# Gate and up of two gated feed-forwards with their columns on the partitions, and pads that set the moving operands 192 bytes behind the stationary ones modulo 512

## The chip, the core and the metric

The kernel runs on one core of a Trainium2 chip: TensorE (PE) multiplies matrices, VectorE (DVE) and ScalarE (ACT) work element by element, GpSimd (POOL) does a few small things, SyncE (SP) issues the transfers of the weights. The metric is the time of one execution in device microseconds, as the median of several runs. The profile is of one execution of its own.

## The reference, cut to what matters

Three blocks stand one behind the other on 256 positions with 1024 features: a recurrent block and an attention block, each with a gated feed-forward, and then a block with two attentions and a feed-forward with squared relu. The change is about the two gated feed-forwards:

```python
D_FF = -(-8 * D_MODEL // (3 * 256)) * 256        # 2816

def rmsnorm(x, g):
    y = xf * lax.rsqrt(jnp.mean(xf * xf, axis=-1, keepdims=True) + EPS)
    return (y * g.astype(jnp.float32)).astype(x.dtype)

def swiglu(h, w_gu, w_down):
    u = h @ w_gu
    g, v = u[..., :D_FF], u[..., D_FF:]
    return (jax.nn.silu(g) * v) @ w_down

for layer in range(DEPTH):                       # DEPTH = 2
    ...
    h = h + swiglu(rmsnorm(h, norm_g[layer, 1]), ffn_w_gu[layer], ffn_w_down[layer])
```

## The kernel before

**Products.** Every matmul runs in fp32r, and every operand is split into a rounded high part and a low part (`whi`, `wlo` for weights, `xth`, `xtl` for activations with features on the partitions), so that a product takes three matmuls: high by high, high by low, low by high. A stationary operand is 128 x 128. The weights come in units of 1 MB (`units`, 2048 columns on 128 partitions): SP's queue brings a unit into one of four buffers `raw`, ACT rounds it into one of three `whi` (line 1347), DVE subtracts into `wlo` (line 1877) and signals `low_done`, PE uses it and signals `unit_used`, which frees the buffer. `split_ahead(key)` on ACT and DVE does that work up to two units ahead of the one named.

**Two forms of a projection.** In `piece` the positions are stationary (a tile of 128 of `xth`) and 512 columns of the weights move, so that the result has positions on the partitions. In `project_T` 128 columns of the weights are stationary and the 256 positions of `xth` move, so that the result has weight columns on the partitions: 48 matmuls of 256 columns for a unit, where `piece` takes 24 of 512. `accumulate` is the product with the second weight of a feed-forward, with 512 weight columns moving.

**A gated feed-forward** (`ffn`, f = 0 and 1) has 11 blocks of 256 hidden columns. A block is two units for gate and up (each with four of the eight chunks of features, 256 columns of gate beside 256 of up) and a unit for down. PE makes gate and up with `piece` for both tiles of positions in banks 4 and 5; ACT takes Silu of the gate, scaled by rstd, per tile; DVE multiplies by up and rstd (`h_made`). PE turns the four 128 x 128 pieces into bank 6 (`turn_h`, line 600) amid the next block's products; ACT rounds them into `hth`, DVE subtracts into `htl` (`h_split`), and PE adds down of block b - 1 behind gate and up of block b into banks 0 to 3. Behind the last block DVE adds the banks to `xres` (`add_half`), while PE turns quarters of the new `xres` for the next stage. The order of instructions on each engine is the order of the code; engines meet at semaphores alone.

**Other stages that use `project_T`** are the input of the recurrent block (12 units), `qa` (4 units) and `gates2` (8 units, in halves between the attention steps) of the third block, and the relu feed-forward (blocks 2 to 15); `branch` does the same for the second attention (96 matmuls with moving `xth`). The first two blocks of the relu feed-forward move the weights instead, from `whi` and from `ahead_hi`, with `xth` stationary. In the recurrent block the gates move `ch` and `cl`.

**Addresses.** Tensors lie one behind the other in the order of the `sb` calls. `whi`, `wlo`, `xres`, `xth` and `xtl` have 8192 bytes each on a partition and `hth`, `htl` 2048, all multiples of 512, so that they begin at the same place modulo 512. From the end of `work` to `ch` there are 32,448 bytes, which is 192 modulo 512; `mh` and `ahead_hi` begin 192 bytes behind `whi` modulo 512 as well. All the slices that a matmul takes of them begin at a multiple of 512 bytes.

Of the kernel before, what the change touches and what calls it, by code (L numbers as in the profile page):

```python
# [8 lines left out]
ACT = mybir.ActivationFunctionType  # L9
# [68 lines left out]
class Steps:  # L78
# [25 lines left out]
    "lam_log", "decay", "bias_halved", "exps", "sq_in", "sqrts", "scanned", "made", "p_round", "p_ready",  # L104

    "gate_up", "act_gate", "h_made", "h_turned", "h_round", "h_split",
# [17 lines left out]
def build(nc, a, out):  # L124
    with ExitStack() as top:
# [260 lines left out]
        TURN_BANK = (5, 7)  # L386
        SLAB2_BANKS = {8: (4, 5), 9: (2, 3), 10: (2, 3), 11: (2, 3)}
# [207 lines left out]
        def tensor_program(pe):  # L595
# [128 lines left out]
            def ffn(f, n, j, acc, turn_next):  # L724

                nb = n // FB
                g0 = (0, 11)[f]

                def turn_h(b):
                    s = b % 2  # L730
                    pe.wait_ge(sig["h_made"], 2 * (g0 + b) + 2)
                    if b:
                        pe.wait_ge(sig["h_split"], g0 + b)
                    else:
                        pe.wait_ge(sig["in_lo"], 16 * j + 8)
                    for t in range(NT):
                        for c in range(2):
                            m = tr(banks[6][:, S * c + P * t:S * c + P * (t + 1)],
                                   work[:, 2 + s, S * t + P * c:S * t + P * (c + 1)])
                    m.then_inc(sig["h_turned"], 1)  # L740

                for b in range(nb + 1):
                    if b < nb:
                        for hf in range(2):
                            hi, lo = take(("gu", f, b, hf))
                            for t in range(NT):
                                if hf == 0 and b:
                                    pe.wait_ge(sig["h_made"], 2 * (g0 + b - 1) + t + 1)
                                m = piece(banks[4 + t][:, :], t, hf, hi, lo, xth, xtl, 512,
                                          j if b == 0 else None, opening(j, acc) if b == 0 else None)  # L750
                                if t == 1:
                                    m.then_inc(sig["unit_used"], 1)
                                elif hf == 1:
                                    m.then_inc(sig["gate_up"], 1)
                                elif b:
                                    turn_h(b - 1)
                    if b:
                        hi, lo = take(("down", f, b - 1))
                        pe.wait_ge(sig["h_split"], g0 + b)
                        aside = {nb - 1: lambda: turn_h(nb - 1), nb: turn_next}.get(b)  # L760
                        accumulate((1, 3)[f], hi, lo, hth[(b - 1) % 2], htl[(b - 1) % 2], 0, b == 1, b == nb, aside)

            def ffn_relu(n):
# [16 lines left out]
                def turn_h(b):  # L780

                    pe.wait_ge(sig["h_made"], 2 * g0 + b + 1)
# [12 lines left out]
                for b in range(2, nb):  # L795
                    hi, lo = take(("gate", 2, b))
                    pe.wait_ge(sig["act_gate"], 2 * g0 + b - 1)
# [350 lines left out]
            for u4 in range(4):  # L1148
                hi, lo = take(("qa", u4))
                project_T(hi, lo, QK_BANK[u4], xth, xtl).then_inc(sig["unit_used"], 1)  # L1150
                if u4 == 0:
                    pe.wait_ge(sig["half_set"], 2)
                    pe.wait_ge(sig["spread"], 1)
# [175 lines left out]
        def scalar_program(act):  # L1329
# [65 lines left out]
            def ffn(f, n, j, aside=None):  # L1395
                nb = n // FB
                g0 = (0, 11)[f]
                for b in range(nb + 1):
                    s = b % 2
                    if b < nb:  # L1400
                        split_ahead(("gu", f, b, 0))
                        if b == 0:
                            act.wait_ge(sig["rstd_done"], 2 + j + 1)
                        else:
                            split_ahead(("gu", f, b, 1))
                        for t in range(NT):
                            if t == 0:
                                act.wait_ge(sig["gate_up"], g0 + b + 1)
                            else:
                                act.wait_ge(sig["unit_used"], U[("gu", f, b, 1)] + 1)  # L1410
                            if b >= 2:
                                act.wait_ge(sig["h_made"], 2 * (g0 + b - 2) + t + 1)
                            fn(work[:, s, S * t:S * (t + 1)], banks[4 + t][:, 0:FB], ACT.Silu,
                               scale=rstd[:, t:t + 1]).then_inc(sig["act_gate"], 1)
                        if b == 0:
                            split_ahead(("gu", f, b, 1))
                    if b:
# [1345 lines left out]
```

## Time and profile before

| | before |
|---|---|
| median of 3 runs | 1131.43 us |
| lowest and highest run | 1130.02 and 1137.0 us |
| the profiled execution's own time | 1131.98 us |
| its span, first to last instruction | 1130.2 us |
| mean granted clock of TensorE | 0.991 |
| PE busy | 1086.7 us, 96% |
| DVE busy | 708.4 us, 63% |
| ACT busy | 574.3 us, 51% |

The time of an execution is the span and 1.8 us around it. Busy times of PE overlap: a matmul's record lasts longer than the distance to the next one's start, so that paces are read from starts. A group of instructions is named by line, engine, operation and its tensors, written first and read behind the arrow, the moving operand of a matmul ahead of the stationary one.

### The profile page before, as it was taken

Reading aid. Unit: us, or ns where it says so; the run is one execution under the profiler, and the core shown is the slowest. Engines: PE = TensorE matmul, PEld = TensorE weight load, DVE = VectorE, ACT = ScalarE, POOL = GpSimd, SP = SyncE. Lnnn points to the kernel's source line nnn. Section 1 sums busy time; section 2 is a strip of 40 time slices with the busy share of each in tenths; the row PEclk is TensorE's granted clock in tenths of the full one; section 3 lists DMA queues with packets and bytes.
Section 4 is the critical chain, followed back from the end, with each engine's and each line's share of the span. In section 5 each row is a group of like instructions: output and inputs, shape, how many; then the busy total and the mean of one; then the engine's idle time right before and its main releaser. Section 6 shows DMA issues by size and latency. Waiting matters only on the chain.

```text
span 1130.2 us, 15598 instructions
## 1 busy us (share of the span) xinstructions
PE 1086.7 (96%) x6326; PEld 948.3 (84%) x6326; DVE 708.4 (63%) x935; ACT 574.3 (51%) x819; POOL 32.3 (3%) x46
## 2 busy tenths in 40 slices
PE   6999899999999899998999999999999998999997
PEld 5998688888888899776888888898799878899996
DVE  6877764544558765775565455475667586555556
ACT  5899563443456454654544354454455343444441
POOL 1100010000000000000100000000000100000000
PEclk9999999999999899999999999999999999999999
DMA  6654556556544665001484654654343454655541
GB/s 208 203 160 156 161 182 224 178 161 220 186 149 150 170 222 192 1 1 39 140 285 162 221 184 160 216 175 160 117 145 113 166 193 142 210 192 182 193 139 37
DMA packets 128502, 183.50 MB, mean 162 GB/s; under 512 B 7680, under 2 KB 104128, under 8 KB 128304
## 3 DMA queue, kind: packets, MB, share of 16 engines
q1 hardware_dynamic: 126912, 178.08, 48.5%
q0 software_dynamic: 1232, 4.08, 1.3%
q8 instruction: 50, 0.82, 0.3%
q10 hardware_dynamic: 288, 0.36, 0.1%
q14 instruction: 20, 0.16, 0.0%
HBM read 181.45 MB, written 1.05 MB: 161 GB/s over the span
## 4 chain that ended last, share of the span: by engine, by line
PE 84%; DVE 6%; ACT 6%; issue 2%; DMA 0%; POOL 0%; DVEq 0%; ACTq 0%
PE bank L597 80%; PE bank L600 4%; ACT whi L1347 2%; ACT L1334 2%; DVE wlo L1877 1%; DVE xres L1883 1%; ACT work L1334 1%; DVE xc L1883 1%; DVE bn L2664 0%; ACT ii L1334 0%; ACT rr L1334 0%; DMA xres<-in_x 0%; DVE xtl L1877 0%; DVE ob L1877 0%; ACT xc L1334 0%
## 5 line engine op out<-in xcount | busy, mean ns | idle before, releaser
L1877 DVE TENSOR_TENSOR wlo<-raw,whi 128x2048 fp32r<-128x2048 f32 (+2 forms) x173 | 389.6, 2257 | 169.7 <-ACT whi L1347 168.1
L1347 ACT CAST whi<-raw 128x2048 fp32r<-128x2048 f32 (+4 forms) x172 | 323.2, 1885 | 93.2 <-PE bank L597 93.2
L597 PE MATMUL bank<-whi,xth 128*128 128x512 f32 (+2 forms) x528 | 206.8, 395 | 5.6 <-DVE xtl L1877 5.6
L597 PE MATMUL bank<-wlo,xth 128*128 128x512 f32 (+2 forms) x528 | 202.0, 386 | 0.0
L597 PE MATMUL bank<-xth,whi 128*128 128x256 f32 x640 | 183.0, 288 | 4.9 <-DVE wlo L1877 2.8
L597 PE MATMUL bank<-xtl,whi 128*128 128x256 f32 x640 | 180.9, 285 | 0.0
L597 PE MATMUL bank<-xth,wlo 128*128 128x256 f32 x640 | 179.2, 284 | 0.0
L597 PE MATMUL bank<-whi,xtl 128*128 128x512 f32 (+2 forms) x528 | 143.6, 386 | 0.0
L597 PEld LDWEIGHTS bank<-xth,whi 128*128 128x128 f32 x640 | 122.9, 193 | 8.1 <-DVE wlo L1877 3.4
L597 PEld LDWEIGHTS bank<-xtl,whi 128*128 128x128 f32 x640 | 122.9, 193 | 0.6
L597 PEld LDWEIGHTS bank<-whi,xth 128*128 128x128 f32 x528 | 99.5, 189 | 27.8 <-issue 8.7
L597 PEld LDWEIGHTS bank<-xth,wlo 128*128 128x128 f32 x640 | 122.0, 192 | 0.0
L597 PEld LDWEIGHTS bank<-whi,xtl 128*128 128x128 f32 x528 | 99.0, 188 | 19.6
L597 PEld LDWEIGHTS bank<-wlo,xth 128*128 128x128 f32 x528 | 99.7, 189 | 18.5
L1334 ACT ACTIVATE pb<-bank,nm 128x128 f32<-128x128 f32 (+1 forms) x96 | 39.9, 421 | 70.6 <-DVE nm L2556 31.9
L1425 ACT CAST hth<-bank 128x512 fp32r<-128x512 f32 x22 | 12.9, 587 | 107.6 <-PE bank L600 107.6
L1877 DVE TENSOR_TENSOR htl<-bank,hth 128x512 fp32r<-128x512 f32 x24 | 16.6, 690 | 77.0 <-ACT hth L1425 77.0
L597 PE MATMUL bank<-whi,hth 128*128 128x512 f32 (+1 forms) x192 | 60.4, 382 | 0.0
L597 PE MATMUL bank<-whi,htl 128*128 128x512 f32 (+1 forms) x192 | 60.0, 380 | 0.0
L597 PE MATMUL bank<-wlo,hth 128*128 128x512 f32 (+1 forms) x192 | 60.0, 380 | 0.0
L597 PE MATMUL bank<-whi,mh 128*128 128x512 f32 x160 | 52.4, 393 | 2.0 <-DVE wlo L1877 2.0
L1334 ACT ACTIVATE work<-bank,rstd 128x256 f32<-128x256 f32 (+1 forms) x46 | 22.3, 486 | 60.3 <-PE bank L597 60.2
(273 smaller groups left out, 1542.8 us busy)
## 6 DMA issues: line engine op xcount, KB each, us to landing
raw<-in_ffn_w_gu SPq DMA_DIRECT2D x88, 512.0 KB, 5.0
raw<-in_w_ff SPq DMA_DIRECT2D x32, 1024.0 KB, 5.4
raw<-in_ffn_w_down SPq DMA_DIRECT2D x22, 1024.0 KB, 4.9
raw<-in_w_in SPq DMA_DIRECT2D x20, 1024.0 KB, 5.1
raw<-in_a_w_in SPq DMA_DIRECT2D x12, 1024.0 KB, 6.7
raw<-in_b_w_q SPq DMA_DIRECT2D x8, 792.0 KB, 5.8
raw<-in_a_w_out SPq DMA_DIRECT2D x6, 1024.0 KB, 4.9
raw<-in_kv_w SPq DMA_DIRECT2D x6, 1024.0 KB, 5.2
```

The costliest lines, as they stand in the source:

```text
L597: return pe.matmul(out_, lhs, rhs, start=start, stop=stop, skip_group_check=True)
L600: return pe.transpose(out_, x, ident[0:n, 0:n])
L1334: return act.activation(out_, x, func, bias=bias, scale=scale, accum_out=accum)
L1347: act.copy(hi_of(u)[0:np_, 0:n], raw[u % N_RAW][0:np_, 0:n]).then_inc(sig["rounded"], 1)
L1425: act.copy(flat(hth[s][:, :, :]), banks[6][:, :]).then_inc(sig["h_round"], 1)
L1877: return dve.tensor_tensor(out_, x, y, op)
L1883: return dve.scalar_tensor_tensor(out_, x, s, y, op0, op1)
```

## The change

From block 1 on, the two units of a block are gate (all eight chunks of features, 256 columns) and up in the same form, made with `project_T` in two pairs of banks (5 and 7 for gate, 6 and 4 for up). The result has hidden columns on the partitions, as down wants it, and is not turned. The factor rstd is then one per column, not per partition: PE spreads it over the partitions with one product of `ones` and a diagonal that DVE makes (`spread_root`), ACT copies it into `rep`, DVE scales the gate by it (`gate_scaled`), ACT takes Silu in SBUF, and DVE multiplies by up. Up's own factor is left out there and applied when `add_half` adds the sum to `xres`. Block 0 stays in the old form and is turned once. Four tensors of padding (`x_pad` 192 bytes, `h_pad` 320, `m_pad` 320, `ahead_pad` 384) move `xth` and `xtl` to 192 bytes behind `whi` modulo 512, `hth` back to the place of `whi`, `mh` to the place of `whi`, and `ahead_hi` to 192 behind `xth`.

```diff
+        sb("x_pad", [P, 48], F32)
         xth = sb("xth", [P, KD, S], F32R)
         xtl = sb("xtl", [P, KD, S], F32R)
+        sb("h_pad", [P, 80], F32)
         hth = [sb(f"hth{i}", [P, 2, S], F32R) for i in range(2)]
...
+        sb("m_pad", [P, 80], F32, ph)
         mh = sb("mh", [P, KD, S], F32R, ph)
...
+        sb("ahead_pad", [P, 96], F32, ph)
         ahead_hi = sb("ahead_hi", [P, UNIT], F32R, ph)
...
-                        U[("gu", f, b, hf)] = len(units)
-                        units.append(("pair", (up, 4 * hf, FB * b, n)))
+                        if b == 0:
+                            U[("gu", f, b, hf)] = len(units)
+                            units.append(("pair", (up, 4 * hf, FB * b, n)))
+                        else:
+                            add_w(("gu", f, b, hf), rows(up, 0, KD, n * hf + FB * b, FB))
...
+        GATE_BANK, UP_BANK = (5, 7), (6, 4)
...
             def ffn(f, n, j, acc, turn_next):
...
+                mm(banks[6][:, 0:S], ones[:, :], rot_tmp[:, 0, 0:S], True, True).then_inc(sig["rep"], 1)
+                for b in range(1, nb + 1):
                     if b < nb:
+                        hi, lo = take(("gu", f, b, 0))
+                        if b >= 3:
+                            pe.wait_ge(sig["gate_scaled"], 10 * f + b - 2)
...
+                        project_T(hi, lo, GATE_BANK[b % 2], xth, xtl).then_inc(sig["unit_used"], 1)
+                        if b == 1:
...
+                                    m = tr(banks[6][:, S * c + P * t:S * c + P * (t + 1)],
+                                           work[:, 2, S * t + P * c:S * t + P * (c + 1)])
+                            m.then_inc(sig["h_turned"], 1)
+                        hi, lo = take(("gu", f, b, 1))
...
+                        project_T(hi, lo, UP_BANK[b % 2], xth, xtl).then_inc(sig["unit_used"], 1)
+                    hi, lo = take(("down", f, b - 1))
+                    pe.wait_ge(sig["h_split"], g0 + b)
+                    accumulate((1, 3)[f], hi, lo, hth[(b - 1) % 2], htl[(b - 1) % 2], 0, b == 1, b == nb,
+                               turn_next if b == nb else None)
...
             def ffn(f, n, j, aside=None):
...
+                        split_ahead(("gu", f, b, 0))
+                        act.wait_ge(sig["gate_scaled"], 10 * f + b)
+                        fn(work[:, s, :], work[:, s, :], ACT.Silu).then_inc(sig["act_gate"], 1)
+                        split_ahead(("gu", f, b, 1))
+                    split_ahead(("down", f, b - 1))
...
+                        act.copy(flat(hth[s][:, :, :]), work[:, 2 + s, :]).then_inc(sig["h_round"], 1)
...
             def add_half(i, t, n, alpha=None):
...
+                if i in (1, 3):
+                    return stt(x, banks[b][:, :], rstd[:, t:t + 1], x, ALU.mult, ALU.add)
...
             def ffn(f, n, j, aside=None):
...
+                        dve.wait_ge(sig["unit_used"], U[("gu", f, b, 0)] + 1)
+                        tt(work[:, s, :].rearrange("p (c q) -> p c q", c=2),
+                           banks[GATE_BANK[s]][:, :].rearrange("p (c q) -> p c q", c=2),
+                           rep[:, None, :].to_broadcast([P, 2, S]), ALU.mult).then_inc(sig["gate_scaled"], 1)
+                        split_ahead(("gu", f, b, 1))
+                        dve.wait_ge(sig["act_gate"], m0 + b + 2)
+                        dve.wait_ge(sig["unit_used"], U[("gu", f, b, 1)] + 1)
+                        tt(work[:, 2 + s, :], work[:, s, :], banks[UP_BANK[s]][:, :],
+                           ALU.mult).then_inc(sig["h_made"], 1)
+                    split_ahead(("down", f, b - 1), 1 if b == nb else 2)
```

How the instructions stand now. On PE, in the first feed-forward, this is where block 0's result is turned, before: the four transposes (line 600) stand behind the first tile of block 1's first unit (`whi0`).

```order
L597 MATMUL bank4<-whi0,xth 128x512
L597 MATMUL bank4<-wlo0,xth 128x512
L597 MATMUL bank4<-whi0,xtl 128x512 x4
L600 MATMUL bank6<-cst,work 128x128 x4
L597 MATMUL bank5<-whi0,xth 128x512
```

At the same place on PE now: the end of block 0, the product that spreads rstd, and the start of block 1's gate.

```order
L608 MATMUL bank5<-whi2,xth 128x512
L608 MATMUL bank5<-wlo2,xth 128x512
L608 MATMUL bank5<-whi2,xtl 128x512 x4
L608 MATMUL bank6<-rot_tmp,ones 128x256
L608 MATMUL bank7<-xth,whi0 128x256
L608 MATMUL bank7<-xtl,whi0 128x256
```

Some 40 rows further on PE now: the end of block 1's gate, the transposes of block 0, and the start of block 1's up.

```order
L608 MATMUL bank7<-xth,whi0 128x256
L608 MATMUL bank7<-xtl,whi0 128x256
L608 MATMUL bank7<-xth,wlo0 128x256
L611 MATMUL bank6<-cst,work 128x128 x4
L608 MATMUL bank4<-xth,whi1 128x256
```

The operands have changed their parts (`xth` moves, `whi` stands), and the transposes stand once in a feed-forward where they stood in every block.

On DVE, in the first feed-forward from block 0's multiplications (`work<-bank4,...`) to the low part of block 1's `htl1`, before:

```order
L1883 SCALAR_TENSOR_TENSOR work<-bank4,rstd,work 128x256
L1883 SCALAR_TENSOR_TENSOR work<-bank5,rstd,work 128x256
L1877 TENSOR_TENSOR wlo1<-raw1,whi1 128x2048
L1877 TENSOR_TENSOR htl0<-bank6,hth0 128x512
L1877 TENSOR_TENSOR wlo2<-raw2,whi2 128x2048
L1877 TENSOR_TENSOR wlo0<-raw3,whi0 128x2048
L1883 SCALAR_TENSOR_TENSOR work<-bank4,rstd,work 128x256
L1883 SCALAR_TENSOR_TENSOR work<-bank5,rstd,work 128x256
L1877 TENSOR_TENSOR wlo1<-raw0,whi1 128x2048
L1877 TENSOR_TENSOR htl1<-bank6,hth1 128x512
```

The same stretch of DVE now:

```order
L1895 TENSOR_TENSOR work<-work,bank4 128x256
L1895 TENSOR_TENSOR work<-work,bank5 128x256
L1895 TENSOR_TENSOR wlo1<-raw1,whi1 128x2048
L1895 TENSOR_TENSOR htl0<-bank6,hth0 128x512
L1895 TENSOR_TENSOR wlo2<-raw2,whi2 128x2048
L1895 TENSOR_TENSOR work<-bank7,rep 128x512
L1895 TENSOR_TENSOR wlo0<-raw3,whi0 128x2048
L1895 TENSOR_TENSOR work<-work,bank4 128x512
L1895 TENSOR_TENSOR wlo1<-raw0,whi1 128x2048
L1895 TENSOR_TENSOR htl1<-work,hth1 128x512
```

The scaling of the gate (`work<-bank7,rep`) has come between the two splits that stood together (`wlo2`, `wlo0`), and the product with up stands behind the second of them.

On ACT, from block 0's Silu to block 1's `hth1`, before:

```order
L1334 ACTIVATE work<-bank5,rstd 128x256
L1347 CAST whi1<-raw1 128x2048
L1425 CAST hth0<-bank6 128x512
L1347 CAST whi2<-raw2 128x2048
L1347 CAST whi0<-raw3 128x2048
L1334 ACTIVATE work<-bank4,rstd 128x256
L1334 ACTIVATE work<-bank5,rstd 128x256
L1347 CAST whi1<-raw0 128x2048
L1425 CAST hth1<-bank6 128x512
```

The same stretch of ACT now:

```order
L1351 ACTIVATE work<-bank5,rstd 128x256
L1425 COPY rep<-bank6 128x256
L1364 CAST whi1<-raw1 128x2048
L1428 CAST hth0<-bank6 128x512
L1364 CAST whi2<-raw2 128x2048
L1351 ACTIVATE work<-work 128x512
L1364 CAST whi0<-raw3 128x2048
L1364 CAST whi1<-raw0 128x2048
L1443 CAST hth1<-work 128x512
```

The rounding of the next block's gate (`whi0<-raw3`) now stands behind this block's Silu, which waits for DVE's scaling; before, it stood ahead of it.

## Rows read from the trace of the kernel before

**Rows 1.** The page, part 1: busy us, share of the span, instructions.
```profile
PE 1086.7 (96%) x6326; PEld 948.3 (84%) x6326; DVE 708.4 (63%) x935; ACT 574.3 (51%) x819; POOL 32.3 (3%) x46
```
**Rows 2.** The page, part 4: the chain that ended last, by engine.
```profile
PE 84%; DVE 6%; ACT 6%; issue 2%; DMA 0%; POOL 0%; DVEq 0%; ACTq 0%
```
**Rows 3.** Timeline of PE, one gated block: start us, us, engine, line, operation, operands.
```profile
294.84 0.39 PE L597 MATMUL bank<-whi,xth 128*128 128x512 f32 x1
...
306.19 0.61 PE L597 MATMUL bank<-whi,hth 128*128 128x512 f32 x2
...
311.63 0.39 PE L597 MATMUL bank<-whi,xth 128*128 128x512 f32 x1
```
**Rows 4.** Timeline of PE, one block of the relu feed-forward.
```profile
971.07 0.62 PE L597 MATMUL bank<-whi,mh 128*128 128x512 f32 x2
...
976.56 0.28 PE L597 MATMUL bank<-xth,whi 128*128 128x256 f32 x1
...
982.32 0.62 PE L597 MATMUL bank<-whi,mh 128*128 128x512 f32 x2
```
**Rows 5.** Timeline of PE, recurrent gates, and the projection behind them.
```profile
38.89 0.29 PE L597 MATMUL bank<-ch,whi 128*128 128x256 f32 x1
...
43.67 0.28 PE L597 MATMUL bank<-xth,whi 128*128 128x256 f32 x1
```
**Rows 6.** Timeline of PE, first two relu blocks, second tile.
```profile
949.40 0.28 PE L597 MATMUL bank<-whi,xth 128*128 128x256 f32 x1
...
949.76 0.29 PE L597 MATMUL bank<-ahead_hi,xth 128*128 128x256 f32 x1
...
952.50 0.60 PE L600 MATMUL bank<-cst,work 128*128 128x128 f32 x4
```
**Rows 7.** Groups of PE by shape: count | busy us, mean ns | idle before.
```profile
L597 PE MATMUL bank<-whi,xth 128*128 128x512 f32 x496 | 196.7, 401 | 2.6 <-DVE xtl L1877 2.6
...
L597 PE MATMUL bank<-xth,whi 128*128 128x256 f32 x640 | 183.0, 288 | 4.9 <-DVE wlo L1877 2.8 <-DVE gT L1877 0.8 <-DVE xtl L1877 0.7
```
**Rows 8.** The chain in order of time, pieces: start us, us, what.
```profile
14.76 24.31 PE bank L597 x192
39.09 0.60 ACT xb L1477
...
741.21 30.77 PE bank L597 x226
...
866.72 4.22 PE bank L597 x34
...
878.83 0.70 DVE sub_stat L2592
...
894.40 28.51 PE bank L597 x192
```
**Rows 9.** Timeline of PE, the product that spreads rstd in the third block.
```profile
754.11 0.59 PE L597 MATMUL bank<-rot_tmp,ones 128*128 128x256 f32 x2
...
754.66 0.28 PE L597 MATMUL bank<-xtl,whi 128*128 128x256 f32 x1
```
**Rows 10.** Groups of DVE and ACT by shape, columns as in rows 7.
```profile
L1877 DVE TENSOR_TENSOR wlo<-raw,whi 128x2048 fp32r<-128x2048 f32 x155 | 354.6, 2292 | 155.1 <-ACT whi L1347 153.9
L1883 DVE SCALAR_TENSOR_TENSOR work<-bank,rstd,work 128x256 f32<-128x256 f32 x44 | 21.2, 482 | 26.7 <-ACT work L1334 26.7
...
L1877 DVE TENSOR_TENSOR htl<-bank,hth 128x512 fp32r<-128x512 f32 x24 | 16.6, 690 | 77.0 <-ACT hth L1425 77.0
...
L1347 ACT CAST whi<-raw 128x2048 fp32r<-128x2048 f32 x154 | 293.9, 1914 | 81.5 <-PE bank L597 81.5
...
L1334 ACT ACTIVATE work<-bank,rstd 128x256 f32<-128x256 f32 x44 | 21.0, 476 | 60.3 <-PE bank L597 60.2
...
L1425 ACT CAST hth<-bank 128x512 fp32r<-128x512 f32 x22 | 12.9, 587 | 107.6 <-PE bank L600 107.6
...
L1334 ACT ACTIVATE work<-bank 128x512 f32<-128x512 f32 x16 | 9.6, 600 | 50.9 <-PE bank L597 50.9
```

More of the change, by code:

```diff
@@ L742, in ffn @@
-                for b in range(nb + 1):
-                    if b < nb:
-                        for hf in range(2):
-                            hi, lo = take(("gu", f, b, hf))
-                            for t in range(NT):
[L747 to L761, printed above, removed]
@@ new lines, in ffn @@
+                g0, m0 = 11 * f, 12 * f
+                for hf in range(2):
+                    hi, lo = take(("gu", f, 0, hf))
+                    for t in range(NT):
+                        m = piece(banks[4 + t][:, :], t, hf, hi, lo, xth, xtl, 512, j, opening(j, acc))
+                        if t == 1:
+                            m.then_inc(sig["unit_used"], 1)
+                        elif hf == 1:
+                            m.then_inc(sig["gate_up"], 1)
+                pe.wait_ge(sig["half_set"], 2)
@@ L1396, in ffn @@
                 nb = n // FB
-                g0 = (0, 11)[f]
-                for b in range(nb + 1):
+                g0, m0 = 11 * f, 12 * f
+                split_ahead(("gu", f, 0, 0))
+                act.wait_ge(sig["rstd_done"], 2 + j + 1)
+                for t in range(NT):
+                    if t == 0:
+                        act.wait_ge(sig["gate_up"], f + 1)
+                    else:
+                        act.wait_ge(sig["unit_used"], U[("gu", f, 0, 1)] + 1)
+                    fn(work[:, 0, S * t:S * (t + 1)], banks[4 + t][:, 0:FB], ACT.Silu,
+                       scale=rstd[:, t:t + 1]).then_inc(sig["act_gate"], 1)
+                act.wait_ge(sig["rep"], f + 1)
+                act.copy(rep[:, :], banks[6][:, 0:S]).then_inc(sig["rep_read"], 1)
+                split_ahead(("gu", f, 0, 1))
+                act.wait_ge(sig["h_turned"], f + 1)
+                act.copy(flat(hth[0][:, :, :]), banks[6][:, :]).then_inc(sig["h_round"], 1)
+                for b in range(1, nb + 1):
                     s = b % 2
@@ L1401, in ffn @@
                         split_ahead(("gu", f, b, 0))
[L1402 to L1417, printed above, removed]
-                        split_ahead(("down", f, b - 1))
-                        if aside is not None:
-                            next(aside, None)
+                        act.wait_ge(sig["gate_scaled"], 10 * f + b)
+                        fn(work[:, s, :], work[:, s, :], ACT.Silu).then_inc(sig["act_gate"], 1)
+                        split_ahead(("gu", f, b, 1))
+                    split_ahead(("down", f, b - 1))
+                    if aside is not None:
+                        next(aside, None)
                     if b < nb:
-                        act.wait_ge(sig["h_turned"], g0 + b + 1)
+                        act.wait_ge(sig["h_made"], m0 + b + 2)
                         if b >= 2:
                             act.wait_ge(sig["unit_used"], U[("down", f, b - 2)] + 1)
-                        act.copy(flat(hth[s][:, :, :]), banks[6][:, :]).then_inc(sig["h_round"], 1)
+                        act.copy(flat(hth[s][:, :, :]), work[:, 2 + s, :]).then_inc(sig["h_round"], 1)
             def ffn_relu(n):
@@ L1910, in first_norm, with spread_root @@
                        ALU.mult).then_inc(sig["zn_dve"], 1)
+            def spread_root():
+                tt(rot_tmp[:, 0, 0:S].rearrange("p (t q) -> p t q", t=NT), ident[:, None, :].to_broadcast([P, NT, P]),
+                   rstd[:, 0:NT, None].to_broadcast([P, NT, P]), ALU.mult).then_inc(sig["spread"], 1)
             def split_quarter(j, g, hi, lo, gain, signals, at0):
```

88 lines of the change are left out of this document (42 added, 46 removed).

## The prediction

> **What bounds the kernel now.** I read the busy shares first: TensorE (PE) is busy for 96% of the span [rows 1], and the chain of work that ended last lies on it for 84% [rows 2]. So I price PE's stream, and then ask where the chain leaves PE, since a faster PE buys nothing there.
>
> PE's records overlap, so I take the pace of a matmul from start to start. A block of the first feed-forward has 48 matmuls of 512 columns for gate and up with four transposes among them, from 294.84 to 306.19 (11.35 us), then 24 for down until 311.63: 5.44 us, 226.7 ns each [rows 3]. 48 x 226.7 ns is 10.88 us, so the four transposes, with the slower matmul behind them, cost 11.35 - 10.88 = 0.47 us.
>
> A projection with 256 moving columns is in the last feed-forward: 48 matmuls from 976.56 to 982.32, 5.76 us, 120.0 ns each [rows 4]. Let d be the moving operand's address minus the stationary one's, modulo 512 bytes. In that stream d is 0. The recurrent gates have d = 192, the same width, the same weight buffers as stationary operands and the same order of three products: 42 matmuls from 38.89 to 43.67, 113.8 ns each [rows 5]. A second pair lies side by side in one stage, with the same stationary operand: moving whi at d = 0 goes at 0.12 us (949.40 to 949.76 for three), moving ahead_hi at d = 192 takes 2.74 us for 24, 114.2 ns [rows 6]. So for 256 columns I read 120 ns at d = 0 and 114 ns at d = 192, for two pairs of tensors and in both roles. For 512 columns it is weaker: 226.7 ns at d = 0 [rows 3], 5.49 us for 24, 228.8 ns, at d = 320 [rows 4].
>
> The Trainium skill speaks against reading this as an address effect: its page "SBUF — State Buffer", section "Who interferes with whom", gives PE two independent read ports, one for the moving and one for the stationary operand, and says that PE never waits on anyone. By it the pad would be worth nothing, and the sum would be that of rival C below. The pairs of [rows 5, 6] disagree with it here.
>
> **The change part by part.**
> *The pads.* They change d for: every projection with moving xth (0 to 192), the 512-column products with stationary xth (0 to 320), those with stationary mh (320 to 0). Down keeps d = 0, and the gates and ahead keep 192. There are 3 x 640 matmuls with moving xth [rows 7]. I count those during which PE carries the chain: the first four units (192, one piece of 24.31 us); then the chain goes to ACT and DVE [rows 8], so the other 384 of the recurrent block count nothing (at most 384 x 6.2 ns = 2.4 us); qa, 192; of the 16 half units of the second gates, the 14 ahead of 878.83, where the chain goes to the norm of o_b, so 14 x 24 = 336; branch b, 96 [rows 8]; the relu feed-forward, 14 x 48 = 672 [rows 4]. That is 1488, worth 1.488 x (120.0 - p) us at a pace of p ns. With p = 113.8: 9.2 us.
> The 512-column matmuls: 480 with stationary mh gain 2.1 ns, 528 with xth outside the changed blocks (496 x 3 less 40 units x 24 [rows 7]) lose 2.1: net -0.1 us. The 48 matmuls of 256 columns at the relu's start come to d = 320, of which no row of that width is clean; between 113.8 and 120 they move 0.3 us, taken as nothing.
>
> *Blocks 1 to 10 of the two feed-forwards.* Each trades 48 x 226.7 ns and four transposes (11.35 us) for 96 matmuls at p. Block 0's four transposes move but stay; block 10's, which stood in a down, go as block 0's come. New is one matmul that spreads rstd over the partitions: the same one in the later stage goes from 754.11 to the second matmul after it at 754.66, 0.55 us where 0.12 is usual, 0.43 us [rows 9]. Per feed-forward the gain is 10 x (11.35 - 0.096p) - 0.43 us: with p = 113.8, 10 x 0.425 - 0.43 = 3.8 us, for two 7.6. So turning the product round gains nothing in itself (96 x 113.8 = 10.92 against 10.88); what is won is the transposes, and only at the better pace.
>
> *Vector and scalar work.* Per block DVE swaps two multiplies of 482 ns for two of 512 columns at about 690 (nearest row: the subtraction from a bank, 690), ACT two Silu of 476 for one of about 600 [rows 10]. Both have room: DVE's three splits and three small ones are 3 x 2.29 + 3 x 0.69 = 8.9 us in a block of 16.4. What can cost is the order. The gate's end now starts scale (DVE 0.69), Silu (ACT 0.60), rounding of the next block's gate weights (ACT 1.91), their low part (DVE 2.29): 5.5 us, before the next gate, which comes after up and down, 5.46 + 5.44 = 10.9 us later. So 5 us to spare, in every block but one. In block 1 ACT first copies h (0.59) behind the transposes and then rounds down 0 (1.91), DVE 2.29: 0.47 + 0.59 + 1.91 + 2.29 = 5.3 us after the gate's end, where PE wants it at 0.47 + 5.46 = 5.9. Behind that the four steps above, 5.3 + 5.5 = 10.8, against 5.9 + 5.44 = 11.4. With some 0.1 us for each hand-over it just fits. The last block is as near: up's end, rounding 1.91, low part 2.29, low part of h 0.69, 4.9 against 5.44. Three near misses in each of two feed-forwards: nothing to 0.5 us each, together I take 0.3.
> The final addition now scales by rstd on its way, one instruction as before, and the gate's product had that factor until now: nothing. The new spread on DVE (256 columns, at most the 482 ns of [rows 10]) stands ahead of a split; DVE waits 155.1 us for ACT ahead of 155 splits [rows 10], 1 us each, which covers it, and that split is wanted by PE only at the end of block 0.
>
> *Transfers.* A gate or up unit comes as one transfer of 1 MB in place of two of 0.5, with the same rows of 1 KB in memory. ACT's rounding waits 81.5 us for PE and for no transfer [rows 10], so a transfer has to come later by more than such a wait (81.5 / 154, half a microsecond) before it costs; taken as nothing.
>
> **Sum.** 9.2 - 0.1 + 7.6 - 0.3 = 16.4 us. The profiled execution took 1131.98 us for a span of 1130.2, 0.55 above the median of the runs, 1131.43. Against the median: 1131.43 - 16.4 = 1115.0 us. As a formula, the gain is 1.488 x (120.0 - p) + 2 x (113.5 - 0.43 - 0.96p) - 0.4 = 404.3 - 3.408p: each ns of pace is worth 3.4 us, and the change breaks even at 118.6 ns.
>
> **The rivals.**
> *A, the forecast*: p between 113.4 (half the 226.7 of [rows 3]) and 115 (as far above the 114.2 of [rows 6] as that is above 113.4): 1113.6 to 1119.0, less what the recurrent block may give, up to 2.4, so 1111 to 1119.
> *B, the new chain in the blocks is late.* Place: the first gate after a down, block by block. For it: four hand-overs between DVE and ACT where there were two. Against: 5 us of room outside blocks 0, 1 and 10. Each us late in all 18 inner hand-overs costs 18 us, so 0.9 us late would undo the change; likelier is 1 us at each of the six near places: 1115 + 6 = 1121 us.
> *C, the pace stays at 120 ns*, because the faster rows come from something other than d. Then the pads give nothing, and 96 matmuls take 11.52 us against 11.35 with transposes: 404.3 - 3.408 x 120 = -4.7 us: 1136.1 us, slower than before. It decides from a pace of 118.6 on. Against it stand the two pairs of [rows 5, 6]. This is the case that the Trainium skill's page "SBUF — State Buffer" ("Who interferes with whom") describes with its separate ports.
> *D, the pads pay only where PE runs alone.* In the recurrent block, qa, the second gates and branch b the neighbours on ACT and DVE take back what PE gains: 816 x 6.2 ns = 5.1 us less: 1120 us. The chain speaks against it for qa and branch b, less clearly among the attention steps.
>
> **How the numbers follow.** A 0.72, B 0.11, C 0.08, D 0.09. The range 1111 to 1121 holds A and D and half of B. A measurement here tells about 1% from no change, 1120.1 and 1142.7 being the bounds. Faster: A, nearly all of whose range lies under 1120.1, 0.70, with half of B and D each, 0.10: 0.80. Slower: only a B that is late by well over 1 us in every block, 0.03. The rest, 0.17, is within 1%.
>
> **What would show it.** Right: starts 113 to 115 ns apart in the relu's and the changed blocks' projections, 10.9 us for the two of a block, a block of 16.4 us where 16.8 were; the relu block at 10.9 us in place of 11.25; no idle time of PE ahead of a gate in blocks 3 to 10. The pads are wrong if those starts stay at 120 ns; the order is wrong if PE waits there for wlo or gate_scaled; D is right if the pace is 114 and qa and the gates' stage end no sooner. I would be most wrong if the d of the gates and of ahead were a coincidence.

## The result, and the profile after

The changed kernel takes 1124.31 us (median of 5 runs, 1124.14 to 1124.65) beside 1132.94 us for the kernel before in the same batch: a ratio of 0.9923, with a 95% interval of 0.9900 to 0.9947. The forecast was 1115.0 us, 1111 to 1121. About half of the expected 16.4 us came: 8.6 us by the medians, and 7.6 us in the profiled executions, whose span went from 1130.2 to 1122.6 us. Part of that is the granted clock of TensorE: all five runs of the changed kernel had 0.994, while the kernel before took 1130.2 to 1131.0 us in later runs at 0.994 or 0.995 and 1135.6 to 1137.2 us in those at 0.986. At a like clock some 6 us are left for the change.

The page of the changed kernel, part 1 (before: [rows 1]):

```profile
PE 1075.5 (96%) x7210; PEld 977.0 (87%) x7210; DVE 716.4 (64%) x937; ACT 566.8 (50%) x801; POOL 32.2 (3%) x46
```

PE is busy for 96% of the span, as before. Its timeline over block 3 of the first feed-forward (before: [rows 3]; columns as there) shows gate and up, down, and the next gate:

```profile
192.39 0.28 PE L608 MATMUL bank<-xth,whi 128*128 128x256 f32 x1
192.51 0.28 PE L608 MATMUL bank<-xtl,whi 128*128 128x256 f32 x1
192.62 0.28 PE L608 MATMUL bank<-xth,wlo 128*128 128x256 f32 x1
...
203.70 0.39 PE L608 MATMUL bank<-whi,hth 128*128 128x512 f32 x1
...
209.14 0.28 PE L608 MATMUL bank<-xth,whi 128*128 128x256 f32 x1
```

The 96 projections take 11.31 us, 117.8 ns each, where 113.8 were forecast. The block is 16.75 us long, after 16.79 before. No matmul among them waits. A block of the relu feed-forward (before: [rows 4]):

```profile
959.70 0.28 PE L608 MATMUL bank<-xth,whi 128*128 128x256 f32 x1
...
965.36 0.39 PE L608 MATMUL bank<-whi,mh 128*128 128x512 f32 x1
...
970.80 0.28 PE L608 MATMUL bank<-xth,whi 128*128 128x256 f32 x1
```

Again 117.8 ns (5.66 us for 48, after 5.76). Down takes 5.44 us where it took 5.49, as forecast for `mh` at d = 0. The group of the projections' first products (before: the second line of [rows 7], idle 4.9 us):

```profile
L608 PE MATMUL bank<-xth,whi 128*128 128x256 f32 x1280 | 360.1, 282 | 5.3 <-DVE wlo L1895 2.9 <-DVE gT L1895 0.9 <-DVE xtl L1895 0.7
```

Twice as many of them wait 0.4 us more in all, so no new wait took the gain. Yet in the same trace the forecast's pace is there too, in the stage of branch b, behind the product with `hth` (d = 0):

```profile
900.48 0.28 PE L608 MATMUL bank<-hth,wlo 128*128 128x256 f32 x1
900.60 0.29 PE L608 MATMUL bank<-xth,whi 128*128 128x256 f32 x1
...
906.05 0.39 PE L608 MATMUL bank<-whi,mh 128*128 128x512 f32 x1
```

48 matmuls in 5.45 us, 113.5 ns, with the same tensors at the same distance. And a stream that was fast before [rows 6] is now slow, after `xth` moved and the stream ahead of it came to d = 320:

```profile
944.33 0.28 PE L608 MATMUL bank<-whi,xtl 128*128 128x256 f32 x1
944.44 0.28 PE L608 MATMUL bank<-ahead_hi,xth 128*128 128x256 f32 x1
...
947.27 0.27 PE L611 MATMUL bank<-cst,work 128*128 128x128 f32 x1
```

24 matmuls in 2.83 us, 117.9 ns, against 114.2 before, with d = 192 both times. So a stream at d = 192 holds one of two paces, 113.3 or 117.8 ns, from its first few matmuls until it ends or a break interrupts it. Where the gain came in, from the start times of the same instructions in both traces:

| stretch | us gained | forecast |
|---|---|---|
| start and first four units (PE begins 0.2 us earlier) | 1.1 | 1.2 |
| rest of the recurrent block, its output, block 0 | 0.7 | 0 |
| first feed-forward, blocks 1 to 10 | 0.7 | 3.8 |
| attention block, block 0 | 0.1 | 0 |
| second feed-forward, blocks 1 to 10 | 0.7 | 3.8 |
| `qa` | 1.0 | 1.2 |
| attention steps with `gates2`, up to o_b's norm | 0.9 | 2.1 |
| branch b | 0.4 | 0.6 |
| merge, norm, start of the relu feed-forward | -0.4 | 0 |
| relu feed-forward from block 2 | 2.3 | 4.2 |

The 0.7 us of the second row are not the pads' either. In the trace before the granted clock is 0.50 (1.2 in place of 2.4 GHz) from 102.0 to 105.4 us and from 129.3 to 132.7; in the changed kernel's it is 1.00 all through that stretch. PE had waited 1.86 us for `wlo` just ahead of the first drop, and 2.12 us at the same place in the changed kernel, where no drop followed. From the end of the first four units to the first product of 512 columns with `xth` it takes 109.1 us before and 108.3 after. Three kernels below that have the pads, and whose traces show both drops of the clock, take 108.8 to 109.3 us (two matmuls cut, a transpose, one matmul cut); the new form alone, without pads and with both drops, takes 108.8.

### The profile page after: what moved, and what is told of

Same layout as the page of the kernel before. It is cut to its first block, busy times and chain, and to the rows that moved or that the text cites. A ratio compares the mean times of both kernels' runs of the same rounds, so it can differ in the third digit from the quotient of the medians.

```text
span 1122.6 us, 17256 instructions
## 1 busy us (share of the span) xinstructions
PE 1075.5 (96%) x7210; PEld 977.0 (87%) x7210; DVE 716.4 (64%) x937; ACT 566.8 (50%) x801; POOL 32.2 (3%) x46
## 4 chain that ended last, share of the span: by engine, by line
PE 58%; DVE 6%; ACT 1%; issue 1%; POOL 0%; DVEq 0%; ACTq 0%
PE bank L608 55%; PE bank L611 3%; DVE wlo L1895 2%; DVE xres L1901 1%; ACT whi L1364 1%; DVE work L1895 1%; DVE work L1901 0%; DVE bn L2699 0%; DVE xtl L1895 0%; DVE ob L1895 0%; DVE o L1895 0%; DVE bank L1895 0%; POOL sub_stat L595 0%; DVE pT L2419 0%; DVE ml L1901 0%
## 5 line engine op out<-in xcount | busy, mean ns | idle before, releaser
L608 PE MATMUL bank<-xth,whi 128*128 128x256 f32 x1280 | 360.1, 282 | 5.3 <-DVE wlo L1895 2.9
L608 PE MATMUL bank<-xtl,whi 128*128 128x256 f32 x1280 | 357.3, 280 | 0.0
L608 PE MATMUL bank<-xth,wlo 128*128 128x256 f32 x1280 | 355.5, 280 | 0.0
L608 PEld LDWEIGHTS bank<-xth,whi 128*128 128x128 f32 x1280 | 240.6, 189 | 9.1 <-issue 3.6
L608 PEld LDWEIGHTS bank<-xth,wlo 128*128 128x128 f32 x1280 | 242.8, 191 | 0.0
L608 PEld LDWEIGHTS bank<-xtl,whi 128*128 128x128 f32 x1280 | 240.7, 189 | 1.3
L608 PE MATMUL bank<-whi,xth 128*128 128x512 f32 (+2 forms) x208 | 80.1, 395 | 5.7 <-DVE xtl L1895 5.7
L608 PE MATMUL bank<-wlo,xth 128*128 128x512 f32 (+2 forms) x208 | 77.4, 382 | 0.0
L608 PE MATMUL bank<-whi,xtl 128*128 128x512 f32 (+2 forms) x208 | 58.1, 383 | 0.0
L608 PEld LDWEIGHTS bank<-whi,xth 128*128 128x128 f32 x208 | 39.3, 190 | 15.5 <-issue 8.3
```

The source lines that it names most:

```text
L608: return pe.matmul(out_, lhs, rhs, start=start, stop=stop, skip_group_check=True)
```

## The experiments

The first theory behind the surprise, "entry": which of the two paces a stream takes is set by what it follows. Its rivals: the splits and transfers beside these stages hold PE back ("traffic"), their banks or weight buffers do ("buffers"), or another distance would have been fast everywhere ("distance"). Ratios are to the kernel before in the same batch.

**Two matmuls cut in halves ahead of each stream.** In `accumulate`, where a gate follows:

```diff
                             for n in ns:
-                                m = mm(banks[2 * t + n][:, :], xl, wh[:, j, 512 * n:512 * n + 512], False, en)
+                                for c in range(0, 512, 256 if halved and (t, j) == (1, 1) else 512):
+                                    w = 256 if halved and (t, j) == (1, 1) else 512
+                                    m = mm(banks[2 * t + n][:, c:c + w], xl, wh[:, j, 512 * n + c:512 * n + c + w],
+                                           False, en)
...
```

> The changed kernel, with one edit: in every down product that stands ahead of a gate of 256 columns (18 in the gated feed-forwards, 13 in the relu one) the last two matmuls of 512 columns are cut into four of 256, which have d = 0. No work is added, and transfers, splits and the vector work stay. Theory 'entry': a stream at d = 192 has two steady paces, 113.3 and 117.8 ns, and which one it takes is set by what it follows, 512-column products giving the slow one and 256-column ones at d = 0 the fast one (as the gates2 unit at 900.60 of the changed kernel's trace does). It expects 113.3 ns in the projections of blocks 2 to 10 and of the relu blocks from 3 on: 96 x 4.5 ns = 0.43 us less in each of 18 blocks and 48 x 4.5 = 0.22 in 13, less 0.03 us each for two cut matmuls (240 ns in place of 227, twice): 18 x 0.40 + 13 x 0.19 = 9.7 us, 1114.6 us. Rival 'traffic': the splits and transfers beside these stages hold PE at 117.8. It expects 117.8 to stay and 31 x 0.03 = 0.9 us more, 1125.2 us. Rival 'buffers': these banks or weight buffers are slow; it expects the same 1125.2 us.

Measured: 1114.62 us (1113.43 to 1117.21), ratio 0.9846 (0.9820 to 0.9872). The timeline of PE, the cut matmuls, the stream behind them, and the next one:

```profile
209.62 0.64 PE L608 MATMUL bank<-whi,htl 128*128 128x256 f32 x4
210.10 0.29 PE L608 MATMUL bank<-xth,whi 128*128 128x256 f32 x1
...
221.00 0.39 PE L608 MATMUL bank<-whi,hth 128*128 128x512 f32 x1
...
226.47 0.29 PE L608 MATMUL bank<-xth,whi 128*128 128x256 f32 x1
```

10.90 us for 96, 113.5 ns, and so in all 18 blocks; the block is 16.37 us long. The relu's streams take 5.46 us. The products, transfers, splits, banks and weight buffers are those of the changed kernel, so "traffic" and "buffers" fall.

**A transpose ahead of each stream.**

```diff
+                        if b >= 2:
+                            tr(banks[GATE_BANK[b % 2]][:, 0:P], ident)
                         project_T(hi, lo, GATE_BANK[b % 2], xth, xtl).then_inc(sig["unit_used"], 1)
...
```

> The changed kernel, with one transpose of the identity (128 columns) ahead of every gate behind a down, in the same 31 places, into a part of the bank that the gate's first matmul overwrites. Theory 'entry', in the form that any break with 512-column products is enough: in the changed kernel's trace streams behind transposes run at 113.3 ns. One transpose is 0.11 us, and up to 0.11 more may pass until the next matmul starts: 18 x (0.43 - 0.11 to 0.22) + 13 x (0.22 - 0.11 to 0.22) = 3.8 to 7.2 us less, 1117 to 1120.5 us, pace 113.3. If only a run of 256-column matmuls sets the fast pace, 117.8 stays and the transposes cost 31 x 0.11 to 0.22: 3.4 to 6.8 us more, 1127.7 to 1131 us. Rivals 'traffic' and 'buffers' expect the latter too.

Measured: 1125.32 us (1120.19 to 1127.6), ratio 0.9928 (0.9901 to 0.9955). This median is no better than the changed kernel's, but it is one of runs at a lower clock: the two runs at 0.994 and 0.996 took 1120.2 and 1120.5 us, some 4 us less than the changed kernel at 0.994, and the four at 0.987 to 0.989 took 1125.0 to 1127.6. So the paces have to tell, and neither expectation holds: the timeline has both, block 4 slow and block 5 fast.

```profile
209.19 0.27 PE L611 MATMUL bank<-cst 128*128 128x128 f32 x1
209.21 0.36 PE L608 MATMUL bank<-xth,whi 128*128 128x256 f32 x1
...
220.60 0.39 PE L608 MATMUL bank<-whi,hth 128*128 128x512 f32 x1
...
226.08 0.37 PE L608 MATMUL bank<-xth,whi 128*128 128x256 f32 x1
...
237.06 0.63 PE L608 MATMUL bank<-whi,hth 128*128 128x512 f32 x2
```

11.39 us, then 10.98, though each begins with the same 0.2 us between its first two starts. From block 4 on the two alternate, ten of 18 being fast. A break lets a stream go either way; why they alternate stays open.

**The pads alone**, on the kernel before (its `ffn` unchanged):

```diff
+        sb("x_pad", [P, 48], F32)
         xth = sb("xth", [P, KD, S], F32R)
         xtl = sb("xtl", [P, KD, S], F32R)
+        sb("h_pad", [P, 80], F32)
...
+        sb("m_pad", [P, 80], F32, ph)
...
+        sb("ahead_pad", [P, 96], F32, ph)
```

> The kernel before with the pads alone (xth 192 bytes behind whi, mh at its place, ahead_hi 192 behind xth), and the feed-forwards in the old form. From the two traces the changed kernel gained 7.6 us, of which 0.5 to 0.6 us in each feed-forward's blocks, so that all else brought 6.4 us. In the old form the 960 products of 512 columns in blocks 1 to 10 now have d = 320. If they stay near 226.7 ns, the pads alone bring 6 to 6.5 us, 1125 to 1126.5 us by the medians; if they go at the 230 ns of block 0 in the changed kernel, they lose 960 x 3.3 ns = 3.2 us again: 1128.5 to 1129.5 us. The prediction's own steps had 9.1 us for this part, 1123 to 1124 us. Rival 'no address effect': nothing, 1132.5 us.

Measured: 1130.76 us, ratio 0.9984 (0.9972 to 0.9997). One gated block in the old form:

```profile
175.61 0.39 PE L601 MATMUL bank<-whi,xth 128*128 128x512 f32 x1
...
187.06 0.62 PE L601 MATMUL bank<-whi,hth 128*128 128x512 f32 x2
...
192.51 0.39 PE L601 MATMUL bank<-whi,xth 128*128 128x512 f32 x1
```

Gate and up take 11.45 us in place of the 11.35 of [rows 3], so 20 blocks give back 2 us of what the pads bring elsewhere. The median lies 1.3 us above the upper of the two ranges expected, the profiled execution, 1127.9 us, between them. The pads alone are worth 0.2% by the medians, and no more than 0.3%; in the profiled executions the span is 4.1 us shorter (1126.1 us beside 1130.2).

**The new form alone**, without pads (four lines less):

```diff
-        sb("x_pad", [P, 48], F32)
...
-        sb("h_pad", [P, 80], F32)
...
-        sb("m_pad", [P, 80], F32, ph)
...
-        sb("ahead_pad", [P, 96], F32, ph)
```

> The changed kernel without the four pads: gate and up of blocks 1 to 10 in the new form at d = 0. If the distance sets the pace, each block takes 96 x 120 ns = 11.52 us in place of 11.35, and the spread of rstd costs 0.43 us in each feed-forward: 2 x (10 x 0.17 + 0.43) = 4.3 us more than before, 1136 to 1137 us by the medians. If the pads do nothing in these blocks (the traffic beside them sets 117.8), the blocks are as in the changed kernel: 1 to 1.2 us less than before, and the rest is as before: 1130.5 to 1132 us.

Measured: 1137.64 us, ratio 1.0041 (1.0022 to 1.0060), slower.

```profile
211.89 0.28 PE L604 MATMUL bank<-xth,whi 128*128 128x256 f32 x1
...
223.40 0.63 PE L604 MATMUL bank<-whi,hth 128*128 128x512 f32 x2
...
228.87 0.28 PE L604 MATMUL bank<-xth,whi 128*128 128x256 f32 x1
```

11.51 us for 96, 119.9 ns, the block 16.98 us: at d = 0 the new form loses, and the distance does set the pace.

**Other distances** (64, 128, 256, 384 bytes; here 64):

```diff
-        sb("x_pad", [P, 48], F32)
+        sb("x_pad", [P, 16], F32)
...
-        sb("h_pad", [P, 80], F32)
+        sb("h_pad", [P, 112], F32)
```

> The changed kernel with d = 64 in place of 192 for moving xth (x_pad 64 bytes, h_pad 448, all else at the same place modulo 512), so stationary xth with moving weights has d = 448. Asked: does another distance give 113.3 ns even behind 512-column products? Theory 'entry' as it now stands (a stream has a fast and a slow pace, and 512-column products lead into the slow one) says nothing of the distance at which this ends; if it holds for every distance but 0, the projections of blocks 2 to 10 stay at 117.8 ns, about 1124 us. Rival 'distance': 192 is merely an unlucky choice, and a stream at another d goes at 113.3 ns whatever it follows: 18 x 0.43 + 13 x 0.22 = 10.6 us less, about 1114 us. If 64 bytes are too few to part the two operands, the pace is 120 ns: 3.4 us per ns, some 7 us more, 1131 us or above.

> The same with d = 128 (stationary xth: 384). Theory 'entry': 117.8 ns in blocks 2 to 10, about 1124 us. Rival 'distance': 113.3 ns there, about 1114 us. As if d were 0: 120 ns, 1131 us or above.

> The same with d = 256, the furthest that two operands can be apart modulo 512, and the same for both forms (stationary xth: 256 too). Theory 'entry': 117.8 ns in blocks 2 to 10, about 1124 us. Rival 'distance': 113.3 ns there, about 1114 us; and the 512-column products with stationary xth, 230 to 232 ns at d = 320, would come down to 226.7: 528 x 4 ns = 2.1 us less again.

> The same with d = 384 (stationary xth: 128). Theory 'entry': 117.8 ns in blocks 2 to 10, about 1124 us. Rival 'distance': 113.3 ns there, about 1114 us. The 256-column streams that showed d = 320 before (moving weights, stationary xth) went at 118 ns, so distances above 256 may be slow whatever they follow: 118 ns in the fast places too, some 2 us more than the changed kernel.

One run each, at granted clocks of 0.994, 0.990, 0.989 and 0.995, beside 1134.12 us at 0.992 for the kernel before. Each stream in a block stands behind 512-column products. That of branch b's first unit stands behind a break of some 1 us, and its first matmul takes 0.19 us to the next. The last column is the attention block's first slab (80 products of 512 columns, moving weights, at 512 - d).

| d | time | 96 in a block | branch b, first 48 | 512 columns |
|---|---|---|---|---|
| 64 | 1129.27 us | 11.31 us, 117.8 ns | 5.52 us | 234 ns |
| 128 | 1138.45 us | 11.52 us, 120.0 ns | 5.77 us | 234 ns |
| 256 | 1135.36 us | 11.51 us, 119.9 ns | 5.83 us | 228 ns |
| 384 | 1134.70 us | 11.51 us, 119.9 ns | 5.78 us | 234 ns |

The rows of d = 64, 128 and 256, a fence each: a block's stream and the down behind it, and branch b's first unit with what follows it (for 64 its second unit too, for 256 the block alone).

```profile
212.00 0.28 PE L608 MATMUL bank<-xth,whi 128*128 128x256 f32 x1
...
223.31 0.40 PE L608 MATMUL bank<-whi,hth 128*128 128x512 f32 x1
...
893.33 0.36 PE L608 MATMUL bank<-xth,whi 128*128 128x256 f32 x1 [0.70 <-DVE xtl L1895]
...
898.85 0.28 PE L608 MATMUL bank<-hth,whi 128*128 128x256 f32 x1
...
904.49 0.28 PE L608 MATMUL bank<-hth,wlo 128*128 128x256 f32 x1
904.61 0.28 PE L608 MATMUL bank<-xth,whi 128*128 128x256 f32 x1
...
910.27 0.40 PE L608 MATMUL bank<-whi,mh 128*128 128x512 f32 x1
```
```profile
212.50 0.28 PE L608 MATMUL bank<-xth,whi 128*128 128x256 f32 x1
...
224.02 0.39 PE L608 MATMUL bank<-whi,hth 128*128 128x512 f32 x1
...
899.40 0.36 PE L608 MATMUL bank<-xth,whi 128*128 128x256 f32 x1 [0.70 <-DVE xtl L1895]
...
905.17 0.28 PE L608 MATMUL bank<-hth,whi 128*128 128x256 f32 x1
```
```profile
212.03 0.28 PE L608 MATMUL bank<-xth,whi 128*128 128x256 f32 x1
...
223.54 0.40 PE L608 MATMUL bank<-whi,hth 128*128 128x512 f32 x1
```

"Distance" falls: none is fast in a block. "Entry" for every distance but 0 falls as well: 256 goes like 0, and at 128 and 384 no stream is fast. At d = 64 the first unit of branch b takes 5.52 us, less 0.19 for its first start 113.4 ns a matmul; at 128 the same sum gives 119 ns, at 256 120. So of the distances tried, the fast pace was seen at 64 and 192 alone. But at 64 a 256-column stream at d = 0 ahead did not lead into it in the one place where it stands there: the second unit of branch b, behind the product with `hth`, takes 5.66 us there, 117.9 ns, where the changed kernel took 5.45. At d = 64 the wide products cost 4 ns each more than at 192 (230 ns in that slab of the changed kernel).

**One matmul cut.** The edit of the first experiment, for the very last matmul of a down alone:

```diff
+                                cut = halved and (t, j, n) == (1, 1, 1)
+                                for c in (0, 256) if cut else (0,):
+                                    w = 256 if cut else 512
...
```

> As the kernel with the cut downs (1114.62 us), but only the last matmul of 512 columns of each of the 31 downs is cut, into two of 256 at d = 0. Asked: how little in front of a stream sets its pace? If the kind of the matmul directly ahead decides, 113.3 ns stay in the projections, and 31 x 13 ns = 0.4 us of cutting are saved: 1114.2 us. If the stream at d = 0 has to settle at its own 120 ns first (in the cut kernel the four go 113, 119, 120, 120), two are too few, and the pace is 117.8 again: 1124.3 + 0.4 = 1124.7 us.

Measured: 1116.19 us (1115.06 to 1116.86), ratio 0.9842 (0.9818 to 0.9866), level with the first experiment's 0.9846. The three matmuls of the first row are a whole one and the two halves; then a relu block's stream and its down:

```profile
974.61 0.62 PE L608 MATMUL bank<-whi,ml 128*128 128x512 f32 x3
975.07 0.29 PE L608 MATMUL bank<-xth,whi 128*128 128x256 f32 x1
...
980.53 0.63 PE L608 MATMUL bank<-whi,mh 128*128 128x512 f32 x2
```

5.46 us: two halves are enough. This version and the first beat both kernels.

**The cut without pads**, a control (the first experiment's edit on the form alone):

> The kernel in the new form without pads (1137.64 us), with the two last matmuls of the 31 downs cut into four. A control: does the cut help by itself? Theory 'entry' has a fast pace only where the distance allows one; at d = 0 each stream stays at 119.9 ns, and the cuts cost 31 x 0.03 = 0.9 us: 1138 to 1139 us. If the cut gains by something else (a wait that it moves, the width itself), it gains here too, up to 9.7 us: 1128 us.

Measured: 1138.58 us, ratio 1.0035 (1.0017 to 1.0052), as slow as without the cut.

```profile
212.30 0.64 PE L604 MATMUL bank<-whi,htl 128*128 128x256 f32 x4
212.77 0.28 PE L604 MATMUL bank<-xth,whi 128*128 128x256 f32 x1
...
224.29 0.40 PE L604 MATMUL bank<-whi,hth 128*128 128x512 f32 x1
```

11.52 us: the cut does nothing by itself.

**Pads and cut without the new form** (on the pads alone, the cut in the relu's downs):

> The kernel before with the pads (1130.76 us), the feed-forwards in the old form, and the cut in the 13 downs of the relu feed-forward alone. It shows what pads and entry are worth without the new form. Theory 'entry': the relu blocks from 3 on go from 117.8 to 113.3 ns, 13 x (0.22 - 0.03) = 2.4 us less, 1128.3 us. Against the 1114.62 us of the kernel with all three, the new form is then worth 13.7 us: 18 x 0.40 of the fast pace's, the four transposes, and the 512-column products at d = 320 that it takes out. Rival 'traffic': nothing, 1131 us.

Measured: 1127.96 us, ratio 0.9950 (0.9930 to 0.9969); the relu's streams take 5.46 us.

```profile
987.36 0.29 PE L601 MATMUL bank<-xth,whi 128*128 128x256 f32 x1
...
992.82 0.39 PE L601 MATMUL bank<-whi,mh 128*128 128x512 f32 x1
```

In this batch the kernel with all three took 1116.19 us, so the new form with its entry is worth 11.8 us beside the pads, not 13.7. Of it, 18 x (16.90 - 16.36) = 9.7 us are seen in the blocks (175.61 to 192.51 above; 16.36 with one cut).

**Halves at another distance.** Does the width of the halves count, or their d = 0? On the kernel with one matmul cut, in the relu feed-forward alone:

```diff
-        sb("m_pad", [P, 80], F32, ph)
...
-        sb("ahead_pad", [P, 96], F32, ph)
+        sb("ahead_pad", [P, 176], F32, ph)
```

> The kernel with one cut matmul ahead of each stream (1116.19 us), with mh put back to 192 bytes behind whi (m_pad gone, ahead_hi kept at its place by a longer pad). In the relu feed-forward the downs, and the two halves of the cut matmul among them, now have d = 320 in place of 0; the gated feed-forwards keep d = 0 for theirs. Asked: is it the width of the matmul ahead or its distance that leads into the fast pace? If the width, the relu blocks from 3 on stay at 113.7 ns on average (5.46 us for 48), and only the 512-column products lose, 16 x 24 x 2 ns = 0.8 us. If the distance, those blocks go back to 117.8 ns (5.65 us), 13 x 0.19 = 2.5 us more beside the 0.8; the stream behind the slow 256-column stream at d = 320 in the changed kernel (ahead_hi, 117.6 ns) speaks for this. The gated blocks stay at 10.90 us either way.

One run, 1126.26 us at a granted clock of 0.985, beside 1130.88 us at 0.995 for the kernel before, so that the paces tell more than the times.

```profile
970.43 0.63 PE L607 MATMUL bank<-whi,ml 128*128 128x512 f32 x3
970.90 0.28 PE L607 MATMUL bank<-xth,whi 128*128 128x256 f32 x1
...
976.55 0.40 PE L607 MATMUL bank<-whi,mh 128*128 128x512 f32 x1
```

5.65 us, the slow pace, in every relu block behind a cut down, while the gated blocks, whose halves kept d = 0, stay at 10.90 us: it is the distance of the matmuls ahead, not their width. Whether that of the halves alone or that of the whole down counts is not separated here, since both moved. The downs at d = 320 ran at 233 ns here, not at the 228.8 that [rows 4] gave, so the 0.8 us that I expected for them come to 384 x 6.5 ns = 2.5 us at that pace. So streams of 512 columns, too, have shown two paces at one distance.

## Why the prediction was wrong, point by point

**The step that failed** is "So for 256 columns I read 120 ns at d = 0 and 114 ns at d = 192". The 120 held (119.9 in the new form without pads). The 114 held only for streams that come out of a 256-column stream at d = 0, or by chance out of a break. Both rows that I had read it from were of that kind: `ahead_hi` stands behind `whi` moving at d = 0, which is the first line of [rows 6], and the gates of [rows 5] stood behind a projection with `xth`, then at d = 0. The places to which I carried it, the changed blocks and the relu's, stand behind 512-column products, where the pace is 117.8. So the mechanism was there, and the term p was mis-sized for just the stages that carried most of the sum. It could have been asked of the trace of before: what stands ahead of the two fast streams, and what will stand ahead of the new ones?

**What follows from it by the prediction's own terms.** At 117.8 ns blocks 2 to 10 give 18 x (11.35 - 11.31) = 0.7 us, or 1.0 by the mean of the blocks before, 16.80 us, of which [rows 3] is a shorter one. The two blocks 1, whose streams follow the spread of rstd and the transposes and ran at 113 to 114 ns from their fourth or sixth matmul on, lose 0.3 us each, and the transposes that are gone from the last downs give 0.5 each. The table above has 1.4 us, where 7.6 were forecast. The relu's 672 projections give 1.5 in place of 4.2; with 14 x 0.05 us for `mh` that is 2.2, near the table's 2.3. The break-even of 118.6 ns was right in sense: 117.8 lies just under it, and the new form without pads, at 119.9, came out slower, 1137.64 us where rival C had 1136.1. With the fast pace restored by a cut the kernel takes 1114.62 us, close to the forecast, so nearly all that was missing was p in these blocks. That the two agree to 0.4 us is in part chance: `gates2` falls short of its term (rival D).

**Rival B (the chain of vector and scalar work is late)** is out: 5.3 us of idle time for twice the projections where there were 4.9. Even with blocks of 16.37 us none waits, in blocks 1 and 10 as little as in the others, so the order cost nothing; how much of the room of some 5 us was left, no wait tells.

**Rival C (no address effect)** is out. The Trainium skill's page "SBUF — State Buffer", section "Who interferes with whom", has PE read both operands through ports of its own and wait for nobody, from which I had drawn that the distance changes nothing. The traces disagree with that, with 113.5, 117.8 and 119.9 ns for one stream at different distances and entries.

**Rival D (pads pay only where PE runs alone)** was right in one place. `qa` kept 1.0 of 1.2 us. Branch b kept 0.4 of 0.6, and the wait for `wlo` behind it, ahead of the merge, took that back (2.04 us before, 2.53 after). `gates2` lost by pace, not to its neighbours. Of its 14 half units seven came to the fast pace behind the break that each has ahead of it, 2.82 to 2.85 us for 24, and seven stayed at the slow one, 2.91 to 2.93; before, all took 2.95 to 2.98. One of each, the first start taking 0.20 us:

```profile
845.64 0.36 PE L608 MATMUL bank<-xth,whi 128*128 128x256 f32 x1
...
848.46 0.38 PE L611 MATMUL bank<-cst,pb 128*128 128x128 f32 x2
...
849.95 0.36 PE L608 MATMUL bank<-xth,whi 128*128 128x256 f32 x1
...
852.87 0.27 PE L611 MATMUL bank<-cst,pb 128*128 128x128 f32 x1
```

In the recurrent block behind the first four units the pads gave nothing, as forecast: PE was ahead by 2.7 us at 77 us and waits took it down to 1.4 at 88, near the 1.1 it had had.

**Small terms.** `mh` at d = 0: 5.49 to 5.44 us, as worked out. `xth` stationary at d = 320: from 228 to 230 ns in the attention block's first slab, near the 2.1 ns taken.

## What to carry to other kernels

A pace read from one stream holds for another only if the new one also follows the same kind of work: read the rows ahead of the stream as well as its own. Here the moving operand should lie 192 bytes behind the stationary one modulo 512, and a narrow matmul at d = 0 should come directly ahead; cutting the last wide product in two does that for 13 ns. At 64 bytes the fast pace occurs too, but behind a 256-column stream at d = 0 it was not reached. A granted clock that went from 0.986 to 0.995 moved the kernel before by as much as the change did, so runs should be compared at a like clock, or by the paces of their streams. A change of form that wins or loses within 1 ns of pace should first be tried in one block, for its pace.

## What the runs showed of the hardware that I had not expected

A stream of 256-column fp32r matmuls can hold either of two paces for its whole length, 96 matmuls and more, with the same tensors, distance, banks and weight buffers. In nanoseconds of the records the starts go 113, 113, 114 in the one and 117, 118, 118 in the other; in the fast one a matmul starts 110 ns after its own weight load started, in the slow one 114 to 115. Behind the cut of four halves the starts go 113, 119, 120, 120, then 121, 122, 116, 114, and from there on the fast pattern: two or three slow matmuls, and it is caught. Behind waits the outcome varies between executions of nearly the same code: two projections of the recurrent block took 10.88 us in the changed kernel (42.51 to 53.39) and 11.31 us in the first kernel with cut downs, where no instruction ahead of them differs. Why distances of 64 and 192 allow the fast pace and 128 does not, and why a stream at d = 0 ahead leads into it at 192 and not at 64, no run here shows.
